# Summing the squares of three norms on Pool ahead of the ones matmuls

### What is the reference?

```python
def rmsnorm(x, g):
    return x * lax.rsqrt(jnp.mean(x * x, axis=-1, keepdims=True) + EPS) * g

h = rmsnorm(r, g_mix)                                    # "mix"
proj = h @ w_in                                          # u | B | C | h
y = concat(pool_mix(u), B * causal_dwconv(C * h))
r = r + y @ w_out
h2 = rmsnorm(r, g_ffn)                                   # "ffn"
a, v = split(causal_dwconv(h2 @ w_up))
r = r + (silu(a) * v) @ w_down
gate = sigmoid(rmsnorm(r, g_ple) @ w_ple_gate)           # "ple"
r = r + gate * (p @ w_ple_proj)
y = rmsnorm(r, g_final)                                  # "fin"
```

### What was edited?

For three norms (first norm of blocks 3 and 4, final norm of block 2) Pool adds the squares of different chunks in place, in 7, 5 and 4 additions, and the ones matmuls then take what is left: one, three and one. Before it was eight, eight, and five (VectorE adds three pairs of the final norm, before and after). The squares share places in GB with a new order. Block 4's squares move on ScalarE from the second halves of blocks 1 and 2 of the last down projection to the second half of block 1 and the first half of block 2. Block 2's final norm is summed and closed in tile B's output projection, together with block 3's FFN norm, and its PSUM bank is held there and no longer from the gates to the u stage.

```diff
+FOLDED = (("mix", 3), ("mix", 4), ("fin", 2))
+PLACE = (0, 1, 2, 3, 4, 5, 1, 3)
+GPLACE = (0, 1, 2, 3, 6, 7)
+ADD_SQ = {(0, 1): 1, (2, 3): 3, (4, 5): 5, (1, 3): 7}
+ADD_AFTER = {(0, 2): ((0, 1), (2, 3)), (4, 1): ((4, 5), (1, 3)), (0, 4): ((0, 2), (4, 1))}
+DVE_ADDS = ((0, 1), (2, 3), (4, 5))
+def last_adds(kind, b):
+    return ((0, 2), (4, 5), (1, 3)) if (kind, b) == ("mix", 4) else ((0, 4),)
...
@@ walk_u
             if b == 3:
-                self.take_root("fin", 2)
-                self.rest_stat("fin", 2)
...
@@ walk_proj
+        if kind == "po" and b == LASTB:
+            self.hold_stat("fin", 2)
...
                 self.rest_stat(norm, blks[bi - 1])
+                if kind == "po" and b == LASTB:
+                    self.take_root("fin", 2)
+                    self.rest_stat("fin", 2)
...
@@ TensorE
-                    if b == 3:
-                        ones("fin", 2)
...
+            def closing(t, b):
+                def ready_sums():
+                    ones("ffn", b)
+                    if t == 1:
+                        ones("fin", 2)
+                return ready_sums
...
-                                 order=PROJ_ORDER, after={3: lambda: ones("ffn", blks[bi - 1])} if bi else None)
+                                 order=PROJ_ORDER, after={3: closing(t, blks[bi - 1])} if bi else None)
...
-                    if t == 0 and pi == 1 and gi in (1, 2):
-                        ones("mix", 3, 4)
+                    if t == 0 and pi == 1 and gi == 2:
+                        ones("mix", 3)
...
-                        if t == 0 and bi == 2 and oc == 1:
-                            ones("mix", 4, 4)
...
-                        if b != LASTB and oc in (5, 7):
+                        if b not in (2, LASTB) and oc in (5, 7):
                             ones("fin", b, 1)
...
@@ ScalarE
-                        close("fin", 2)
...
+                    if b == LASTB:
+                        close("fin", 2)
...
-                        if t == 0 and bi and oc >= 4:
-                            square("mix", 4, 4 * bi + oc - 8)
+                        if t == 0 and bi == 1 and oc >= 4:
+                            square("mix", 4, oc - 4)
+                        if t == 0 and bi == 2 and oc < 4:
+                            square("mix", 4, oc + 4)
...
@@ Pool
+            def fold(kind, b, *adds):
+                for p, q in adds:
...
+                    e.tensor_tensor(out=place_at(kind, b, p), in0=place_at(kind, b, p), in1=place_at(kind, b, q),
+                                    op=ALU.add).then_inc(pool_done, POOL.tick("add", kind, b, p, q))
...
                 for j in range(4):
+                    if t == 1 and j == 1:
+                        fold("fin", 2, (0, 2), (1, 3), (4, 1), (0, 4))
...
+                        if t == 0 and kind == "ple":
+                            fold("mix", 4, *{(1, 5): ((0, 1),), (2, 0): ((2, 3), (0, 2)),
+                                             (2, 3): ((4, 5), (1, 3))}.get((bi, oc), ()))
...
-                        for ocs in down_groups(t):
+                        for gi, ocs in enumerate(down_groups(t)):
+                            if t == 0 and pi == 1 and gi < 2:
+                                fold("mix", 3, *(((0, 1), (2, 3), (4, 5), (0, 2), (1, 3)), ((4, 1), (0, 4)))[gi])
                             weights(len(ocs))
```

More of the change, by code:

```diff
@@ L361, in walk_gate @@
     def walk_gate(self, t, bi, b):
-        self.hold_stat("fin", b)
+        if b != 2:
+            self.hold_stat("fin", b)
         for oc in range(8):
@@ L503, in sq_at, with place_at @@
         def sq_at(kind, b, k):
-            n = BN[b]
-            if (kind, b) == ("mix", 3):
[L507 to L512, removed]
+            if (kind, b) in FOLDED:
+                return place_at(kind, b, PLACE[k])
+            if kind == "fin":
+                o = GSLOT[b] * BW
+                return GB[:, GSQ[k], o:o + BN[b]]
+            return h_at(b, k)
+        def place_at(kind, b, p):
+            if (kind, b) == ("mix", 3):
+                o = p // 2 * BW
+                return GB[:, 6 + p % 2, o:o + BN[b]]
+            o = (0 if kind == "mix" else GSLOT[b]) * BW
+            return GB[:, GPLACE[p], o:o + BN[b]]
         def norm_in(kind, b, k):
@@ L527, in terms @@
         def terms(kind, b):
+            if (kind, b) in FOLDED:
+                return [("sum", add) for add in last_adds(kind, b)]
             pairs = NORMS[kind, b][0]
@@ L603, in ones @@
                         w.wait_ge(dve_done, DVE("ones"))
-                    if what == "pair" and kind == "fin":
+                    if what == "sum":
+                        w.wait_ge(pool_done, POOL("add", kind, b, *m))
+                    elif what == "pair" and kind == "fin":
                         w.wait_ge(dve_done, DVE("pair", kind, b, m))
@@ L613, in ones @@
                         w.wait_ge(act_done, ACT("sq", kind, b, m))
-                    e.matmul(stat_at(kind, b), ONES[:, :], sq_at(kind, b, 2 * m if what == "pair" else m),
-                             start=i == 0, stop=i == len(todo) - 1).then_inc(pe_done, PE.tick("one", kind, b, i))
+                    rhs = place_at(kind, b, m[0]) if what == "sum" else sq_at(kind, b, 2 * m if what == "pair" else m)
+                    e.matmul(stat_at(kind, b), ONES[:, :], rhs, start=i == 0,
+                             stop=i == len(todo) - 1).then_inc(pe_done, PE.tick("one", kind, b, i))
                     i += 1
@@ L804, in square @@
                     w.wait_ge(pool_done, POOL("r", b, k))
-                if k >= 6 and (kind == "fin" or (kind == "mix" and b > 2)):
-                    if kind == "fin" and b != LASTB and k == 7:
+                if k >= 6 and (kind, b) in FOLDED:
+                    if kind == "fin":
+                        w.wait_ge(dve_done, DVE("pair", kind, b, k - 6))
+                    else:
+                        w.wait_ge(pool_done, POOL("add", kind, b, *DVE_ADDS[k - 6]))
+                elif k >= 6 and kind == "fin":
+                    if b != LASTB and k == 7:
                         w.wait_ge(dve_done, DVE("pair", kind, b, 0))
@@ L1308, in weights @@
                     sent[0] += 1
+            def fold(kind, b, *adds):
+                for p, q in adds:
+                    if (p, q) in ADD_SQ:
+                        w.wait_ge(act_done, ACT("sq", kind, b, ADD_SQ[p, q]))
+                    for before in ADD_AFTER.get((p, q), ()):
+                        if kind == "fin" and before in DVE_ADDS:
+                            w.wait_ge(dve_done, DVE("pair", kind, b, DVE_ADDS.index(before)))
+                        else:
+                            w.wait_ge(pool_done, POOL("add", kind, b, *before))
+                    e.tensor_tensor(out=place_at(kind, b, p), in0=place_at(kind, b, p), in1=place_at(kind, b, q),
+                                    op=ALU.add).then_inc(pool_done, POOL.tick("add", kind, b, p, q))
             def conv_stage(t):
```

### Where does the old version spend its time?

One profiled execution on the slowest core, in us unless ns is written; L12 is line 12 of the kernel. 1 busy time (PEld: TensorE's weight loads), 2 busy tenths in 40 slices (PEclk: granted clock), 3 DMA queues, 4 the chain that ended last, 5 costly groups with the idle time before them and its releaser, 6 DMA issues.

```text
span 820.2 us, 12657 instructions; the slowest of 8 cores (819.6 to 820.2 us)
## 1 busy us (share of the span) xinstructions
PE 792.8 (97%) x4128; PEld 771.7 (94%) x4128; DVE 557.6 (68%) x821; ACT 352.6 (43%) x580; POOL 318.5 (39%) x409
## 2 busy tenths in 40 slices
PE   4899999999999999999999999999999999999994
PEld 3799999999999999999999999999999999999993
DVE  3577746977655774577755768686787876677556
ACT  2523334555203552455546564315552142355464
POOL 2110125254412442244445575225255155255452
PEclk9999999999999999999999999999999999999997
DMA  9853344364362326343355319795477957657634
GB/s 263 256 163 101 108 137 106 100 180 129 114 227 73 108 78 171 87 137 121 103 156 153 95 52 262 207 253 140 128 215 233 308 160 191 195 161 218 164 84 167
DMA packets 36063, 129.29 MB, mean 158 GB/s; under 512 B 4224, under 2 KB 6912, under 8 KB 35232
## 3 DMA queue, kind: packets, MB, share of 16 engines
q0 software_dynamic: 30928, 107.38, 46.3%
q1 hardware_dynamic: 5072, 21.10, 8.2%
HBM read 119.44 MB, written 9.88 MB: 158 GB/s over the span
## 4 chain that ended last, share of the span: by engine, by line
PE 88%; DVE 7%; issue 2%; ACT 2%; DMA 1%; DVEq 0%; SPq 0%; ACTq 0%
PE PS L588 69%; PE PS L574 14%; DVE SCR L1173 4%; PE PS L614 3%; PE PS L743 2%; DVE H L1019 1%; DMA R<-xT 1%; DVE R L1019 0%; PE PS L652 0%; DVE SCR L1043 0%; ACT SCR L911 0%; ACT PS L815 0%; DVE SCR L1034 0%; ACT H L810 0%; ACT PS L829 0%
## 5 line engine op out<-in xcount | busy, mean ns | idle before, releaser
L588 PE MATMUL PS<-H,WS 128*128 128x418 f32 (+3 forms) x2560 | 494.7, 351 | 0.7 <-ACT SCR L843 0.5
L588 PEld LDWEIGHTS PS<-H,WS 128*128 128x128 f32 x2560 | 477.7, 188 | 8.3 <-issue 2.7
L1173 DVE SCALAR_TENSOR_TENSOR SCR<-PS,VEC,SCR 128x832 f32<-128x832 f32 (+3 forms) x288 | 247.2, 872 | 74.0 <-ACT SCR L911 57.6
L1370 POOL TENSOR_TENSOR GB<-SCR 128x832 fp32r<-128x832 f32 (+3 forms) x72 | 112.2, 1559 | 201.2 <-DVE SCR L1173 123.8
L1307 POOL DMA_DIRECT2D WS<-wst x204 | 111.8, 552 | 181.9 <-PE PS L588 109.7
L911 ACT ACTIVATE SCR<-PS,VEC 128x832 f32<-128x832 f32 (+3 forms) x144 | 125.4, 877 | 114.9 <-PE PS L588 114.7
L588 PE MATMUL PS<-GB,WS 128*128 128x416 f32 (+1 forms) x712 | 137.6, 350 | 0.0
L588 PEld LDWEIGHTS PS<-GB,WS 128*128 128x128 f32 x712 | 132.9, 188 | 0.8
L574 PE MATMUL PS<-GB,WS 128*128 128x416 f32 (+1 forms) x488 | 95.4, 350 | 0.6 <-DVE SCR L1173 0.6
L574 PEld LDWEIGHTS PS<-GB,WS 128*128 128x128 f32 x488 | 90.7, 188 | 2.1 <-issue 1.5
L1019 DVE SCALAR_TENSOR_TENSOR H<-R,VEC,PS 128x416 fp32r<-128x416 f32 (+1 forms) x104 | 61.4, 639 | 42.2 <-ACT PS L829 42.2
(11 more groups left out here) (76 smaller groups left out, 390.1 us busy)
## 6 DMA issues: line engine op xcount, KB each, us to landing
WS<-wst POOLq DMA_DIRECT2D x188, 512.0 KB, 5.2
yT<-R SPq DMA_DIRECT2D x4, 1664.0 KB, 8.9
WS<-wst POOLq DMA_DIRECT2D x16, 384.0 KB, 3.7
R<-xT SPq DMA_DIRECT2D x2, 1664.0 KB, 9.8
R<-xT SPq DMA_DIRECT2D x6, 416.0 KB, 8.0
R<-xT SPq DMA_DIRECT2D x3, 832.0 KB, 11.3
GB<-pT POOLq DMA_DIRECT2D x5, 416.0 KB, 3.7
SCR<-xT SPq DMA_DIRECT2D x1, 1664.0 KB, 12.0
```

The lines of the kernel that those rows point to most:

```text
L588: ins = e.matmul(PS[:, homes.bank[name] + bi, 0:BN[c] + halo], lhs[:, k, :], rhs(c, k), start=k == 0, stop=k == nk - 1)
L1173: e.scalar_tensor_tensor(out=scr(A, S), in0=psv(bk, S, 2 - d, n + 2 - d), scalar=vcol(FW + 44 * (2 - d) + c), in1=scr(A, S), op0=ALU.mult, ...
L1370: e.tensor_tensor(out=g_wide(S, j - PARTS[pi][0]), in0=scr(A, S), in1=scr(V, S), op=ALU.mult).then_inc(pool_done, POOL.tick("g", j, S))
```

### How long did it take before?

| What | Before |
|---|---|
| Time, median of 3 runs | 822.21 us (821.79 to 822.23) |
| Time of the profiled execution | 821.78 us |
| Its span | 820.2 us (cores from 819.6 to 820.2) |
| Granted TensorE clock, by core | 0.992 to 0.995 |
| TensorE (PE) busy | 792.8 us, 97% of the span |
| VectorE (DVE) busy | 557.6 us, 68% |
| ScalarE (ACT) busy | 352.6 us, 43% |
| Pool busy | 318.5 us, 39% |
| Ones matmuls in the trace | 108 (64 on H, 44 on GB) |

### What did the forecast say?

TensorE, busy 792.8 of 820.2 us, was taken to bound the kernel. Sixteen matmuls (3.0 us) plus the 0.38 us wait gave 3.4 us, less a little for new waits: 819.0 us, between 817.7 and 820.6.

### Faster or slower?

Run time stayed within half a per cent, down by 0.25%.

The changed kernel takes 819.69 us (median of 9 runs, 819.22 to 821.66); the kernel before, beside it, 822.07 us (9 runs, 821.68 to 822.46). The ratio is 0.9975, with a 95% interval of 0.9966 to 0.9983: faster by a quarter of a per cent, 2.4 us. The profiled execution took 819.52 us, with a span of 817.9 us on the slowest core (816.6 to 817.9 over the cores) at a granted clock of 0.992 to 0.995, as before.

A forecast was written before the change was run, and what follows sets the result against it.

The forecast's parts named there:

- The matmuls, 16 x 0.187 = 3.0 us: Three norms of blocks 2, 3 and 4: 16 ones matmuls leave TensorE's full stream, 0.187 us each, all 3.0 us expected back.
- The wait of 0.38 us for block 2's last squares: Block 4's squares move ahead on ScalarE, out of the way of block 2's last squares; TensorE's 0.38 us wait is gained.
- Additions that Pool makes for nothing, as it is busy 39%: The 16 additions go to Pool at about 1.07 us each, some 17 us, on an engine busy 39%.
- the weight loads that I watched: Tile A's last down projection: five loads behind two Pool additions slip some 2.2 us; first needed by about 456 us, leaving slack.
- The fourth group of block 4's output projection, a few tenths: Tile B: with one more bank held, this group takes a pool projection's bank that ScalarE empties; a few tenths at most.
- Slower by Pool's late weights, about 824 us: Pool sends weights late behind its additions; TensorE waits in several stages, some 5 us in all; slower given 0.04.

### Why was the prediction right, and where it was not?

I forecast 819.0 us, with a range of 817.7 to 820.6 and faster as by far the likeliest; 819.69 us came. The main cause is what I said it would be: sixteen ones matmuls left the stream of a TensorE that is busy 97% of the time. With sixteen put back, and all else left as changed, the kernel took 821.98 us, the same as the kernel before. But the sum came out near the truth in part by luck, because errors cancelled: gains of about 1.1 us that I had left out (0.5 us from the PSUM banks, and 0.6 us after 564 us whose cause is open) stood against a loss of 2.0 us that I had put at nothing.

- **The matmuls, 16 x 0.187 = 3.0 us.** Right in kind and nearly in size. By tile B's convolution seventeen were gone from the stream (one comes back later, in the output projection), 3.2 us by that price, and TensorE was 4.2 us ahead. Putting sixteen back cost 2.3 us, a quarter less than 3.0; 0.4 us of the difference was taken up in tile A's gates, the rest was not followed up.
- **The wait of 0.38 us for block 2's last squares.** Right: in the kernel after, these ones matmuls run without it.
- **Left out: a further half microsecond.** Moving the hold of one PSUM bank out of the u stage changed the turn in which the eight banks are given out, and a wait of 0.5 us for ScalarE at the start of tile B's convolution went. With the old turn put back, the changed kernel took 820.52 us, 0.8 us more. By this count 3.2 + 0.38 + 0.5 is 4.1 us, against a lead of 4.2.
- **Additions that Pool makes for nothing, as it is busy 39%.** This is the step that failed. I priced them by Pool's own time and asked only whom a late Pool would keep waiting. Twelve of the sixteen stretched no VectorE instruction and show in no wait of TensorE (no run left them out), and the weight loads that I watched went out 1.0 us later and came in time. The four in tile B's convolution cost 2.0 us: they held VectorE up by 2.3 us. A product of 16 columns took 0.87 us instead of 0.24, five applications of a norm 4.56 us instead of 2.89. With these four left out, the kernel took 817.72 us, 1.97 us less, and VectorE had its old durations.
- **The fourth group of block 4's output projection, a few tenths.** It started without a wait. TensorE waited one block earlier, 0.44 and 1.05 us, for VectorE. With the old turn of the banks it still waited 0.9 us for VectorE in the output projection, so the banks only choose where the delay is met.
- **Slower by Pool's late weights, about 824 us.** It did not come. On seven cores of the changed kernel TensorE waits for no weights; on one it does for 2.5 us, once, which the kernel before shows on three cores.

What sets VectorE's rows apart is where they read. Every VectorE instruction that was stretched has both its tensors in SBUF and began while an addition was running. Those that read PSUM kept their time beside an addition: the product of 816 columns in the middle of the four (1.01 us before and after), and all of tile A's. Two that read SBUF alone kept theirs too, because they had begun before the addition: a product of 816 columns (1.07 us, begun 0.61 us before the first addition) and the first of the five applications (0.64 us, begun 0.12 us before the third). There the additions were drawn out, to 1.40 and 1.46 us from 1.08. The Trainium skill says this in "SBUF — State Buffer", sections "SBUF: two separate sides" and "Who interferes with whom": VectorE and Pool share a pair of SBUF ports, a VectorE instruction with two SBUF inputs competes for it with a Pool instruction that reads SBUF, and the later one stands until the earlier has ended. The traces agree: the small product began 0.57 us into Pool's first addition and ended with it (518.62 and 518.58 us), and where VectorE was the earlier one it was Pool's addition that took longer. One measurement goes beyond that rule: with the additions one step earlier, a sum that began 0.2 us into the first addition stood, on three cores of eight, through the second as well (2.42 us), though that addition began after it.

A share of 39% said that Pool had time. It said nothing of what VectorE was reading at that moment, and of the three places of the additions (two of tile A's down projections and tile B's convolution) the last is the only one where VectorE's instructions beside them read SBUF alone.

Open: from 564 us to the end the changed kernel gained another 0.6 us on the kernel before, with or without the four additions; its cause is not known.

### What carries over to other kernels?

Work for Pool is priced by what VectorE does in the same microseconds, not by Pool's idle time: beside VectorE instructions that read PSUM an addition of 408 columns stretched nothing and kept its 1.08 us, beside those with both tensors in SBUF four additions held VectorE up by 2.3 us. An idle time of an engine is slack only if what ends it does not hang on that engine itself; follow the wait one engine further before you fill it. And when a lead is won early in a stream, look for the next stage in which another engine has no idle time, since there it can be given back.

### What did the runs show of the hardware that was not expected?

- VectorE and Pool draw each other out, for the most part the one that began later: two applications of 416 columns took 1.48 and 1.47 us instead of 0.64, and Pool's additions beside them 1.46 and 1.25 us instead of 1.08.
- Beside a VectorE instruction with one operand in PSUM there was no effect on either side: 1.01 us for the product of 816 columns, 1.08 us for Pool's addition next to it.
- The same held for a plain tensor addition as for the scalar-tensor-tensor form: three sums in SBUF took 4.51 us instead of 1.98.
